# Gate logits of a two-block network: the rows held in the array and the gate columns streamed, in place of the gate columns held and the rows streamed

**Profiler page.** One profiled execution on the slowest core, in us unless ns is written; L12 is line 12 of the kernel. 1 busy time (PEld: TensorE's weight loads), 2 busy tenths in 40 slices (PEclk: granted clock), 3 DMA queues, 4 the chain that ended last, 5 costly groups with the idle time before them and its releaser, 6 DMA issues.

```text
span 2075.1 us, 25506 instructions
## 1 busy us (share of the span) xinstructions
PE 2068.8 (100%) x9916; PEld 1735.6 (84%) x9916; DVE 1640.5 (79%) x1846; ACT 1160.7 (56%) x1387; POOL 50.2 (2%) x53
## 2 busy tenths in 40 slices
PE   9999999999999999999999999999999999999999
PEld 7888888888888887878888888888888888888887
DVE  7888788887888876886788668867777777789986
ACT  6766555555556555665555455555555545555553
POOL 0000000000000000110000000000000000000000
PEclk9999999999999999999999999999999999999999
DMA  9667777777674666655475556455555555556653
GB/s 340 210 200 219 220 235 226 212 238 225 248 263 152 223 205 215 205 153 193 137 232 178 204 183 220 156 179 187 181 197 189 183 200 186 183 191 234 222 204 134
DMA packets 117720, 423.30 MB, mean 204 GB/s; under 512 B 13152, under 2 KB 13920, under 8 KB 117344
## 3 DMA queue, kind: packets, MB, share of 16 engines
q1 hardware_dynamic: 109440, 394.66, 55.7%
q0 software_dynamic: 5184, 18.88, 5.2%
q10 hardware_dynamic: 2976, 8.14, 1.2%
HBM read 419.52 MB, written 2.10 MB: 203 GB/s over the span
## 4 chain that ended last, share of the span: by engine, by line
PE 95%; DVE 3%; DMA 1%; ACT 1%; issue 0%; ACTq 0%; DVEq 0%
PE g L898 49%; PE xs L921 9%; PE g L768 8%; PE xs L768 7%; PE g L925 6%; PE g L739 4%; PE g L774 4%; PE xs L774 4%; DVE w_lo L1777 1%; PE xs L809 1%; DMA raw<-in_stream 1%; PE xs L960 1%; PE xs L1093 0%; ACT w_hi L1290 0%; DMA xf<-in_x 0%
## 5 line engine op out<-in xcount | busy, mean ns | idle before, releaser
L1777 DVE TENSOR_TENSOR w_lo<-raw,w_hi 128x1024 fp32r<-128x1024 f32 x631 | 765.6, 1222 | 305.7 <-ACT w_hi L1290 297.6
L1290 ACT ACTIVATE w_hi<-raw 128x1024 fp32r<-128x1024 f32 x631 | 661.5, 1057 | 524.9 <-PE g L898 224.0
L898 PE MATMUL g<-w_hi,in_both 128*128 128x512 f32 x1120 | 357.0, 391 | 1.4 <-DVE w_lo L1852 0.8
L898 PE MATMUL g<-w_hi,mid_both 128*128 128x512 f32 x992 | 320.5, 394 | 0.0
L898 PEld LDWEIGHTS g<-w_hi,in_both 128*128 128x128 f32 x1120 | 210.4, 188 | 46.7 <-DVE w_lo L1777 1.2
L898 PEld LDWEIGHTS g<-w_hi,mid_both 128*128 128x128 f32 x992 | 186.4, 188 | 38.4
L898 PE MATMUL g<-w_lo,in_both 128*128 128x512 f32 x560 | 218.2, 390 | 0.0
L898 PE MATMUL g<-w_lo,mid_both 128*128 128x512 f32 x496 | 193.4, 390 | 0.0
L768 PE MATMUL g<-mlp_both,w_hi 128*128 128x512 f32 x704 | 169.3, 392 | 0.0
L768 PE MATMUL xs<-mlp_both,w_hi 128*128 128x512 f32 x704 | 168.0, 391 | 0.0
L768 PEld LDWEIGHTS xs<-mlp_both,w_hi 128*128 128x128 f32 x704 | 129.5, 188 | 24.9
(11 more groups left out here) (503 smaller groups left out, 3338.5 us busy)
## 6 DMA issues: line engine op xcount, KB each, us to landing
raw<-in_stream SPq DMA_DIRECT2D x631, 512.0 KB, 4.2
d_block<-in_stream SPq DMA_DIRECT2D x28, 512.0 KB, 4.3
o_block<-in_stream SPq DMA_DIRECT2D x24, 512.0 KB, 4.9
v_block<-in_stream SPq DMA_DIRECT2D x20, 512.0 KB, 4.2
ge_block<-in_stream POOLq DMA_DIRECT2D x15, 512.0 KB, 5.5
gm_block<-in_stream SPq DMA_DIRECT2D x12, 512.0 KB, 5.2
ge_block<-in_stream SPq DMA_DIRECT2D x10, 512.0 KB, 4.9
gl_block<-in_stream POOLq DMA_DIRECT2D x6, 512.0 KB, 6.2
```

What stands on the lines that cost most here:

```text
L898: ins = mm(GG[:, bank, :], a[:, kt, t * P:(t + 1) * P], w[:, slot, half_chunk(j)], start=n == 0 and opens(item, bank), stop=ended and n == ...
L1290: activation(w_hi[:, n % RING, :], of[:], ACT.Copy).then_inc(hi_ready, 1)
L1777: v.tensor_tensor(w_lo[:, n % RING, :], of, w_hi[:, n % RING, :].bitcast(F32), ALU.subtract).then_inc(lo_ready, 1)
```

**Timings so far.**

| | us |
|---|---|
| median of 3 runs | 2077.47 |
| lowest and highest | 2076.92, 2077.51 |
| the profiled execution's own time | 2077.05 |
| its span, first to last instruction | 2075.1 |
| TensorE busy | 2068.8 (100%) |
| TensorE weight loads busy | 1735.6 (84%) |
| VectorE busy | 1640.5 (79%) |
| ScalarE busy | 1160.7 (56%) |
| GpSimd busy | 50.2 (2%) |

**Reference program.**

```python
h = rmsnorm_2(x, norm1_g[l])
z = jnp.einsum('bsd,de->bse', h, w_in[l])
f_logf = jax.nn.log_sigmoid((z[..., OFF_FF:OFF_MQ] + fox_f_bias[l]).astype(jnp.float32))
m_ipre = (z[..., OFF_MI:OFF_MF] + m_i_bias[l]).astype(jnp.float32)
m_logf = jax.nn.log_sigmoid((z[..., OFF_MF:OFF_GA] + m_f_bias[l]).astype(jnp.float32))
```

**Modification.** The gate logits are computed with the rows stationary: for each of the two tiles of 128 rows and each of the sixteen blocks of 128 features, one matmul holds the high part of the input and moves the 32 columns of `gw_both` (high and low weights) past it, and one holds the low part and moves the 16 high columns. Those are 64 matmuls with 128x128 stationary tiles. The result has rows on partitions, with the product of the low weights beside that of the high ones; the product of low by low is no longer formed. `gates_by_token`, its tile `fold` and the copy `gate_z` go. VectorE adds the two halves, with two more operations of 128x16.

```diff
             def gate_logits():
                 pe.wait_ge(sem["gw_ready"], 1)
                 pe.wait_ge(sem["own_read"], own_ahead("side"))
-                for kt in range(KD):
-                    ins = mm(OUT[0:32, :], gw_both[:, kt, :, :], norm_mid.both[:, :, kt, :], start=(kt == 0),
-                             stop=(kt == KD - 1))
-                ins.then_inc(sem["gate_z_ready"], 1)
-
-            def gates_by_token():
-
-                pe.wait_ge(sem["gate_z_read"], 1)
-                pe.wait_ge(sem["fold_ready"], 1)
                 for t in range(2):
-                    for part in range(2):
-                        ins = mm(PT[:, t * 16:(t + 1) * 16], gate_z[:, part, t * P:(t + 1) * P], fold[:],
-                                 start=(part == 0), stop=(part == 1))
+                    at_t = slice(t * P, (t + 1) * P)
+                    for kt in range(KD):
+                        mm(OUT[:, t * 32:(t + 1) * 32], norm_mid.hi[:, kt, at_t], gw_both[:, kt, :, :], start=(kt == 0),
+                           stop=False, skip_group_check=True)
+                        ins = mm(OUT[:, t * 32:t * 32 + 16], norm_mid.lo[:, kt, at_t], gw_both[:, kt, 0, :], start=False,
+                                 stop=(kt == KD - 1), skip_group_check=True)
                 ins.then_inc(sem["gz_ready"], 1)
...
-                if c == 3:
-                    gates_by_token()
...
                 if c == 2:
-                    act.wait_ge(sem["gate_z_ready"], 1)
-                    activation(gate_z[:].rearrange("p a b -> p (a b)"), OUT[0:32, :], ACT.Copy).then_inc(sem["gate_z_read"], 1)
                     activation(ones_r[:], ones[0:64, :], ACT.Copy).then_inc(sem["ones_r_ready"], 1)
...
                 if c == 0:
-                    v.tensor_tensor(fold[:], ident[0:32, 0:16], ident[0:32, 16:32], ALU.add).then_inc(sem["fold_ready"], 1)
...
                 if c == 3:
                     dve.wait_ge(sem["gz_ready"], 1)
                     for t in range(2):
-                        ins = v.scalar_tensor_tensor(gz[:, t, :], PT[:, t * 16:(t + 1) * 16], scale[:, t:t + 1],
+                        ins = v.scalar_tensor_tensor(gz[:, t, :], OUT[:, t * 32:t * 32 + 16], scale[:, t:t + 1],
                                                      param("gate_bias", 0, 16), ALU.mult, ALU.add)
+                    link(ins)
+                    for t in range(2):
+                        ins = v.scalar_tensor_tensor(gz[:, t, :], OUT[:, t * 32 + 16:(t + 1) * 32], scale[:, t:t + 1],
+                                                     gz[:, t, :], ALU.mult, ALU.add)
                     link(ins)
```

More of the change, by code:

```diff
@@ L529, in build @@
     ones_r = sb("ones_r", "y", tiny + 1088, [64, P], F32R)
-    fold = sb("fold", "y", tiny + 1696, [32, 16])
     b_cum = sb("b_cum", "y", tiny + 512, [P, 2, M_HEADS])
@@ L543, in build @@
     mask, tri = late[:, 0:256], late[:, 256:384]
-    gate_z = sb("gate_z", "mix", 4.5 * kib, [32, 2, S])
     rows_split = sb("rows_split", "mix", 0, [64, S], F32R)
```

**Forecast.** The prediction took TensorE's full stream as the bound: 7.46 us come and 4.88 go, +2.6 on the profiled 2077.05, so 2079.65, or 2080.0 as median. Its own range was 2079.1 to 2080.9; with rivals, 2078.9 to 2086.0 us.

**Effect.** Change in run time: +0.34%.

The changed kernel takes 2084.16 us, the median of 6 runs (2082.96 to 2085.89), against 2077.45 us for the kernel before (6 runs, 2076.92 to 2077.86). The ratio is 1.0034, with a 95% interval of 1.0024 to 1.0044: it is slower by 6.7 us. The likeliest case of the prediction, 2080.0 us, did not come. The time lies near 2084.7 us, which is the sum of its rival A and of its rival C alike; the trace tells the two apart. The new kernel's runs spread over 2.9 us and those of before over 0.9.

A forecast was written before the change was run, and what follows sets the result against it.

The forecast's parts named there:

- rival A: At the 64 narrow matmuls TensorE's clock falls; midway, +4.6 us on top of +2.6, giving 2084.7 us; chance 0.40.
- rival C: Loads of the 64 matmuls don't overlap, each costing its whole 188 ns: +7.3 us, 2084.7 us; chance 0.05.
- TensorE's gains and losses reach the end one for one: From the gates at 796 us, every microsecond TensorE's stream gains or loses moves the end of the span equally.
- What goes, 4.88 us: On TensorE, sixteen gate products (3.70 us) and the delays of four folding products (1.18 us) leave: 4.88 us together.
- What comes, 0.115 us for each of the 64: New narrow matmuls on TensorE go at weight-load pace: 7.36 us, plus 0.1 for leaving the piece, 7.46 us.
- Rivals B and C: Loads of the 64: the former claims near 0.06 us each, 2076.5 us, chance 0.04; the latter is rival C.
- ScalarE's and VectorE's share at nothing: Removing gate_z and the fold sum gains nothing; VectorE's two added operations, 0.6 us at most, cost nothing.
- The cover: Slack behind VectorE's added operations before running_sums would be late: 1.6 us on ScalarE's side, 2.1 on VectorE's.
- The prediction's own sign for A: Starts going from 0.115 to 0.21 us inside the narrow piece, or wide matmuls 0.43 apart behind it, would show rival A.

The follow-up runs named there:

- the first trace: Profiled execution of the changed kernel (64 narrow matmuls in one piece, against the kernel before), slowest of its six runs: 2085.89 us.
- the second trace: Profiled execution of the changed kernel run again with no edit: 2084.16 us; the median of that rerun was 2084.14 us.
- the four traces: Profiled executions: changed kernel twice (2085.89, 2084.16 us), its narrow matmuls cut into two pieces (2082.76), and only its first 128 rows' products kept (2077.17).
- the piece of 3.6 us: Changed kernel with only the first row tile's 32 narrow matmuls, second tile's logits left out: 2077.38 us, ratio 1.0002 to the kernel before.

**Why the prediction was right or wrong.**

Its range (2078.9 to 2086.0) holds the measured 2084.16, and the time falls where rival A put it, at 2084.7. Rival C's sum is the same, so the number alone would not have told them apart; the starts do. The forecast itself, 2080.0 and "within 0.2%", was the wrong case: the measured +6.7 us is +0.34%, on the slower side.

- **TensorE's gains and losses reach the end one for one.** Right: +8.71 us between the first gate product and the running sums, +8.84 in the execution's time.
- **What goes, 4.88 us.** Borne out within 0.1 to 0.2 us, by the closing of the sums of the changed kernel (8.7 for 8.84) and of the version with 128 columns moving (2.3 for 2.4). It was not measured by itself.
- **What comes, 0.115 us for each of the 64.** At full clock the runs show 0.111, between the transposes' 0.108 and the 0.115 of the f32 rows; with leaving the piece it is 7.15 us, where I had 7.46. Rivals B and C are out: at full clock a new 128-column F32R tile costs neither 0.06 nor 0.19 us.
- **ScalarE's and VectorE's share at nothing.** Right as a price: VectorE's two more operations took 0.38 us, and TensorE's load for the running sums waited 0.30 us for `gl` in both traces. The cover was smaller than I had it, though. I counted 1.6 us on ScalarE's side and expected more of it from TensorE's longer stay. In the first trace `gn` ends at 816.91 and ScalarE turns to the table at 817.48, 0.57 us later:

```profile
816.30 0.38 DVE L2223 SCALAR_TENSOR_TENSOR gz<-xs,scale,gz 128x16 f32<-128x16 f32 x2
816.72 0.19 DVE L2226 SCALAR_TENSOR_TENSOR gn<-gz 128x32 f32<-128x32 f32 x1
...
817.48 1.28 ACT L1614 ACT_TABLE_LOAD   x1
```

  The two `w_hi` around this place start 2.73 us apart there (813.67 and 816.40), and 3.94 before (803.45 and 807.39), for the folding products no longer stand between them on TensorE. Another 0.6 us on VectorE would have used the cover up.
- **The step that failed is the clock,** at the weighing of the rivals. I had all of rival A's terms: the pace of 0.213 us, the half speed behind the piece, a fall midway at +4.6 us on top of +2.6. I gave it 0.40, for against it I set that TensorE never rests, that its loads run without a gap, and that 128-column products with such loads had raised the clock at the start. The run with 128 columns moving shows that the first two were beside the point: the loads were as dense in both, and only the stream differed. The third did not carry over: 128 columns moved there and 24 (mean) here, and the runs with 128 kept the clock where those with 24 lost it. In the first trace the half clock lasted 13.7 us (40 narrow steps and 5 us of wide ones), so the terms were +4.1 and +2.4 there, where I had +3.1 and +1.5. The 1.5 was too low since the rise came 5.0 us after the wide matmuls began, not the 2.9 us that I took from the warm-up; in the second trace it was 5.7 us (806.08 to 811.8). That A's sum came so near is partly luck. In the second trace, whose time is the median, 21 loads went slowly (+2.1) and the wide ones lost 2.8, so A's +3.1 was too high and its +1.5 too low, and the two errors nearly cancel.
- **The prediction's own sign for A** was a pace that goes from 0.115 to 0.21 inside the piece and wide matmuls 0.43 us apart behind it. Both stand in the trace, as 0.111 to 0.213, and 0.43.

The rule on the clock that the prediction drew from the Trainium skill ("TensorE: Matmul & The Clock Gate", Part 1) says that the throttled clock is the default and activity releases it. The traces agree: the wide matmuls brought 1.2 back to 2.4 GHz each time. Busy by the records was not enough to keep it, though: TensorE was busy in 8.60 of 8.60 us from 799.60 and the granted clock there was 0.50.

What stays open is why the fall comes at another point in each execution (799.6, 801.6, 806.3 and 801.1 us in the four traces that have one). The runs of one version gather at a few values some 1.7 us apart (2075.7, 2077.4 and 2079.1 us for the piece of 3.6 us). In the four traces the half clock lasted 13.7, 10.2, 6.8 and 3.4 us, and 1.7 us is half of the 3.4 by which neighbours differ; why these lengths and no others came is open as well.

**What to carry to other kernels.**

A product with few columns costs its weight load, 0.111 us for 128 columns at full clock, so it pays to hold the narrow operand and stream the long one: sixteen matmuls of 512 columns and the turning behind took 4.88 us, the 64 narrow ones 7.15. A long piece of narrow matmuls can also cost TensorE half its clock, in the piece and for microseconds behind it, on work that has nothing to do with it. Cutting the piece into eight of 0.9 us among wide matmuls kept the clock here, as did streaming 128 columns past each tile at the same price; cutting it into two of 3.6 us did not. So before a piece is priced by its pace, ask what the array streams in it, and look at the granted clock by stretch and at the spread of the runs afterwards.

**What the runs showed of the hardware that I had not expected.**

- Busy by its records is not busy for the clock: with TensorE and its loads busy in 8.60 of 8.60 us, the granted clock was 0.50. Moving 128 columns in place of 32 and 16, with the same 64 loads, was free (0.111 us each way) and gave back 4.75 us of median (2084.14 to 2079.39).
- The fall can come when its cause is over, as in the piece of 3.6 us, where all its matmuls ran at 0.11 us and only wide ones behind were slow, from 1.0 us after the piece.
- The time at half clock predicts an execution's length well: 2079.4 us plus half of 13.7, 10.2 and 6.8 us gives 2086.3, 2084.5 and 2082.8, and 2085.89, 2084.16 and 2082.76 were measured.
- The first narrow matmul behind a wide one lets its follower start 0.03 us later (797.71 and 797.74 in the eight pieces) in place of 0.111. Why that step is so short is not shown; it pays for the 0.09 us lost at the other end of a piece.
